# Compression of cached rows: one plain fp32 product in place of three fp32r products, transposed banks copied by two engines

**Profiler page.** The page is one execution under the profiler, slowest core; times in us unless marked ns, Lnnn a source line. Parts: engine busy times, 40 slices in busy tenths (PEclk is TensorE's granted clock), DMA queues, the critical chain, the costliest instruction groups (busy, mean ns, idle before and its releaser), DMA issues. The chain is left out here.

```text
span 2462.8 us, 38086 instructions
## 1 busy us (share of the span) xinstructions
PE 2159.2 (88%) x15542; PEld 1740.0 (71%) x15543; DVE 1315.7 (53%) x1913; ACT 1067.0 (43%) x1688; POOL 143.0 (6%) x176
## 2 busy tenths in 40 slices
PE   6986997799976898888878887699999999999997
PEld 4765996699954675577644454588778787787876
DVE  4125233444313465326733231488888888788885
ACT  3112321333213455224442330267666766667664
POOL 5001140000003100100000000000000000000000
PEclk8997998899988888856889998799999999999998
DMA  5100002554285542203024323489999999999993
GB/s 196 69 1 18 20 21 91 171 165 154 76 254 218 201 158 68 33 1 137 1 111 171 155 110 69 144 288 355 337 319 321 335 329 338 329 324 332 326 338 114
DMA packets 309634, 443.24 MB, mean 180 GB/s; under 512 B 60855, under 2 KB 273031, under 8 KB 306256
## 3 DMA queue, kind: packets, MB, share of 16 engines
q1 hardware_dynamic: 305706, 373.53, 46.1%
q0 software_dynamic: 3456, 67.11, 6.7%
q10 hardware_dynamic: 294, 0.11, 0.0%
HBM read 435.35 MB, written 13.67 MB: 182 GB/s over the span
## 5 line engine op out<-in xcount | busy, mean ns | idle before, releaser
L2763 DVE TENSOR_TENSOR moe.w_gate_up_lo<-mw.w_gate_up,moe.w_gate_up_hi 128x2048 fp32r<-128x2048 f32 x176 | 402.6, 2291 | 121.5 <-ACT moe.w_gate_up_hi L2696 121.3
L2696 ACT CAST moe.w_gate_up_hi<-mw.w_gate_up 128x2048 fp32r<-128x2048 f32 x176 | 335.7, 1909 | 161.5 <-PE moe.b L1050 161.5
L1048 PE MATMUL moe.b<-moe.w_gate_up_hi,moe.x_block_hi 128*128 128x512 f32 x704 | 277.3, 394 | 0.0
L1050 PE MATMUL moe.b<-moe.w_gate_up_hi,moe.x_block_lo 128*128 128x512 f32 x704 | 275.5, 391 | 0.0
L1049 PE MATMUL moe.b<-moe.w_gate_up_lo,moe.x_block_hi 128*128 128x512 f32 x704 | 275.1, 391 | 0.0
L2702 ACT CAST moe.w_down_hi<-mw.w_down 128x1024 fp32r<-128x1024 f32 x176 | 185.2, 1052 | 94.6 <-PE moe.b L1050 79.1
L2763 DVE TENSOR_TENSOR moe.w_down_lo<-mw.w_down,moe.w_down_hi 128x1024 fp32r<-128x1024 f32 x176 | 208.1, 1218 | 18.0 <-ACT moe.w_down_hi L2702 18.0
L1048 PE MATMUL moe.b<-moe.w_down_hi,moe.hidden_t_hi 128*128 128x512 f32 x352 | 148.6, 422 | 21.2 <-issue 18.8
L1050 PEld LDWEIGHTS moe.b<-moe.w_gate_up_hi,moe.x_block_lo 128*128 128x128 f32 x704 | 132.7, 188 | 28.5
L1048 PEld LDWEIGHTS moe.b<-moe.w_gate_up_hi,moe.x_block_hi 128*128 128x128 f32 x704 | 133.1, 189 | 26.3
L1049 PEld LDWEIGHTS moe.b<-moe.w_gate_up_lo,moe.x_block_hi 128*128 128x128 f32 x704 | 133.0, 189 | 26.2
(11 more groups left out here) (615 smaller groups left out, 4187.0 us busy)
## 6 DMA issues: line engine op xcount, KB each, us to landing
mw.w_gate_up<-in_moe_w_gate SPq DMA_DIRECT2D x176, 512.0 KB, 5.9
mw.w_gate_up<-in_moe_w_up SPq DMA_DIRECT2D x176, 512.0 KB, 7.2
mw.w_down<-in_moe_w_down SPq DMA_DIRECT2D x176, 512.0 KB, 6.0
rin.w_rkv<-in_rw_w_rkv SPq DMA_DIRECT2D x3, 4096.0 KB, 18.2
ffn.w<-in_ffn_w_gate SPq DMA_DIRECT2D x11, 1024.0 KB, 5.4
ffn.w<-in_ffn_w_up SPq DMA_DIRECT2D x11, 1024.0 KB, 8.0
ffn.w<-in_ffn_w_down SPq DMA_DIRECT2D x10, 1024.0 KB, 6.0
out_win_kv_sample<-in_state_win_kv SPq DMA_DIRECT2D x1, 8128.0 KB
```

Of the source, the lines that this page charges most:

```text
L1048: nc.tensor.matmul(out, w_hi, x_hi, start=start, stop=False)
L1050: return nc.tensor.matmul(out, w_lo, x_hi, start=False, stop=stop)
L2696: nc.scalar.copy(gu_hi[:, j % HR], M.wgu[:, j % M.RGU]).then_inc(gu_high, 1)
L2763: return nc.vector.tensor_tensor(out, x, high, ALU.subtract)
```

**Old kernel.**

| what | value |
|---|---|
| time, median of 3 runs | 2461.19 us (2452.08 to 2462.34) |
| profiled execution, its own time | 2464.63 us |
| profiled execution, span | 2462.8 us |
| busy in the span: PE / DVE / ACT | 2159.2 / 1315.7 / 1067.0 us |
| window 775 to 972 us (the compression): PE / DVE / ACT busy | 171.26 / 112.19 / 107.48 us |
| granted TensorE clock, 785 to 800, 800 to 835, 835 to 870 us | 0.87, 0.90, 0.67 |
| granted TensorE clock, 870 to 905, 905 to 940, 940 to 960 us | 0.94, 0.95, 1.00 |

**Task.**

```python
kc = rmsnorm(compress(rows[..., 0, :, :], cmp_pe[0], cmp_w1[0], cmp_w2[0]), k_norm_g0)
vc = compress(rows[..., 1, :, :], cmp_pe[1], cmp_w1[1], cmp_w2[1])
# 8 sequences of 2048 cached rows, 4 heads of 64 features, and the 256 prompt rows
```

**Patch.** The weights are copied in fp32, keys' half by ScalarE and values' half by VectorE. In each step ScalarE copies the first turned bank and VectorE the second, both in fp32, and TensorE makes two plain fp32 products (one for each half of the partitions) in place of six fp32r ones. The ring of transposed rows has six entries in place of four. The prompt's products change likewise.

```diff
-        RING, NBAT = 4, NB // 2
-        XH, XL = (s.sb(n, [P, RING, 512], F32R) for n in ("rows_t_hi", "rows_t_lo"))
+        RING, NBAT = 6, NB // 2
+        X = s.sb("rows_t", [P, RING, 512])
-        w1h, w1l = (s.sb(n, [P, 2, SUB, P], F32R) for n in ("w1_hi", "w1_lo"))
+        taps_w = s.sb("w1_kept", [P, 2, SUB, P])
...
 # TensorE, wait_free and products
-                        pe.wait_ge(low, nth[e] + 1)
+                        for r in range(2):
+                            pe.wait_ge(copied[r], nth[e] + 1)
...
-                    for n, (w, m) in enumerate(((w1h, hi), (w1h, lo), (w1l, hi))):
-                        for g2 in range(2):
-                            f = slice(HD * g2, HD * g2 + HD)
-                            last = nc.tensor.matmul(acc[2 * x + g2][:, :], w[f, x, (s_ - g2) % SUB], m[f, :],
-                                                    start=(s_ == 0 and n == 0), stop=(s_ == SUB - 1 and n == 2))
+                    for g2 in range(2):
+                        f = slice(HD * g2, HD * g2 + HD)
+                        last = nc.tensor.matmul(acc[2 * x + g2][:, :], taps_w[f, x, (s_ - g2) % SUB], X[f, t % RING, :],
+                                                start=(s_ == 0), stop=(s_ == SUB - 1))
...
 # TensorE, prompt_products
-                            last = product(nc, pair[e % 2][x][:, 0:HD], w1h[:, x, 2 * c], w1l[:, x, 2 * c], hi[:, cs], lo[:, cs],
-                                           c == 0, c == DC - 1)
+                            last = nc.tensor.matmul(pair[e % 2][x][:, 0:HD], taps_w[:, x, 2 * c], X[:, t % RING, HD * c:HD * c + HD],
+                                                    start=(c == 0), stop=(c == DC - 1))
...
 # ScalarE
-                nc.scalar.copy(w1h[:, :, :, :], w1[:, :, :, :]).then_inc(w_high, 1)
+                nc.scalar.copy(taps_w[:, 0], w1[:, 0]).then_inc(w_ready, 1)
...
-                    for r in range(2):
-                        last = nc.scalar.copy(part_of(XH, e, r), turned_of(e, r))
-                    last.then_inc(high, 1)
+                    nc.scalar.copy(part_of(e, 0), turned_of(e, 0)).then_inc(copied[0], 1)
...
 # VectorE
-                dve.wait_ge(w_high, 1)
-                nc.vector.tensor_tensor(w1l[:, :, :, :], w1[:, :, :, :], w1h[:, :, :, :], ALU.subtract).then_inc(w_ready, 1)
+                dve.wait_ge(K.cmp_in, 16 * CMP_LOADS)
+                nc.vector.tensor_copy(taps_w[:, 1], w1[:, 1]).then_inc(w_ready, 1)
...
-                    dve.wait_ge(high, t + 1)
+                    dve.wait_ge(turned, t + 1)
...
-                    for r in range(2):
-                        last = nc.vector.tensor_tensor(part_of(XL, e, r), turned_of(e, r), part_of(XH, e, r), ALU.subtract)
-                    last.then_inc(low, 1)
+                    nc.vector.tensor_copy(part_of(e, 1), turned_of(e, 1)).then_inc(copied[1], 1)
```

More of the change, by code:

```diff
@@ L1379, in stage_compress @@
         zp_in = s.sem("prompt_rows_in")
-        setup, biased, w_high, w_ready = s.sem("setup"), s.sem("biased"), s.sem("w1_high"), s.sem("w1_ready")
+        setup, biased, w_ready = s.sem("setup"), s.sem("biased"), s.sem("w1_kept")
         pchain, taps_ready = s.sem("pool_step"), s.sem("pe_products_ready")
-        turned, high, low, used = s.sem("turned"), s.sem("rows_high"), s.sem("rows_low"), s.sem("rows_used")
+        turned, copied, used = s.sem("turned"), [s.sem("rows_copied_act"), s.sem("rows_copied_dve")], s.sem("rows_used")
         shifted, summed, silu = s.sem("later_half_moved"), s.sem("halves_added"), s.sem("silu")
@@ L1403, in accumulated, with part_of @@
             return pair[STEPS.index(("prompt",)) % 2][x][f, 0:HD].rearrange("p (n a q) -> p q a n", a=2, q=2)[:, g2, :, first:first + n]
-        def part_of(X, e, r):
+        def part_of(e, r):
             x = X[:, nth[e] % RING]
@@ L1454, in _ @@
                     if k == PIECES:
-                        pool.wait_ge(w_ready, 1)
+                        pool.wait_ge(w_ready, 2)
                         pool.wait_ge(biased, 1)
@@ L1522, in products @@
                     t = nth[e]
-                    pe.wait_ge(high, t + 1)
-                    pe.wait_ge(low, t + 1)
+                    for r in range(2):
+                        pe.wait_ge(copied[r], t + 1)
                     if i and s_ == 0:
                         pe.wait_ge(summed, 2 * ORDER.index(i - 1) + 1 + x)
-                    hi, lo = XH[:, t % RING], XL[:, t % RING]
-                    for n, (w, m) in enumerate(((w1h, hi), (w1h, lo), (w1l, hi))):
-                        for g2 in range(2):
-                            f = slice(HD * g2, HD * g2 + HD)
-                            last = nc.tensor.matmul(acc[2 * x + g2][:, :], w[f, x, (s_ - g2) % SUB], m[f, :],
-                                                    start=(s_ == 0 and n == 0), stop=(s_ == SUB - 1 and n == 2))
+                    for g2 in range(2):
+                        f = slice(HD * g2, HD * g2 + HD)
+                        last = nc.tensor.matmul(acc[2 * x + g2][:, :], taps_w[f, x, (s_ - g2) % SUB], X[f, t % RING, :],
+                                                start=(s_ == 0), stop=(s_ == SUB - 1))
                     last.then_inc(used, 1)
@@ L1539, in prompt_products @@
                         t = nth[e - 2 + x]
-                        hi, lo = XH[:, t % RING], XL[:, t % RING]
                         for c in range(DC):
-                            cs = slice(HD * c, HD * c + HD)
-                            last = product(nc, pair[e % 2][x][:, 0:HD], w1h[:, x, 2 * c], w1l[:, x, 2 * c], hi[:, cs], lo[:, cs],
-                                           c == 0, c == DC - 1)
+                            last = nc.tensor.matmul(pair[e % 2][x][:, 0:HD], taps_w[:, x, 2 * c], X[:, t % RING, HD * c:HD * c + HD],
+                                                    start=(c == 0), stop=(c == DC - 1))
                         last.then_inc(used, 1)
@@ L1566, in _ @@
                 pe.wait_ge(biased, 1)
-                pe.wait_ge(w_ready, 1)
+                pe.wait_ge(w_ready, 2)
                 for e, step in enumerate(STEPS):
```

**Effect.** The edit saved 0.82% of the run time.

The changed kernel takes 2439.59 us (median of 5 runs, 2436.64 to 2442.11), against 2461.19 us (2452.08 to 2464.23) before. The ratio is 0.9918, with a 95% interval of 0.9895 to 0.994. In a later comparison it was 0.9900 (0.988 to 0.9919). It is faster by 0.8 to 1.0%; 2467 us was forecast.

The account below looks back on a forecast made before the run. The prediction took the TensorE, ScalarE and VectorE chain to bound the steady compression step, and TensorE alone after the change. Steps +18, setup -6, prompt products -3, batch ends -3 gave +6 us: 2467 us, range 2450 to 2484.

Parts of the forecast that it names:

- The steady step: Steady compression loop: a step grows from 1.00 to 1.12 us, 15 us more over 128 steps, about 18 with lower-clock steps.
- The wait of 0.20 us in each step: Steady compression loop: TensorE waits 0.20 us per step until VectorE's subtraction frees the banks; the change removes this wait.
- The setup: Before the first product: weights' cast (3.60 us) then subtraction (4.43 us) become two side-by-side half copies, about 2 us; 6 us go.
- The prompt products: Compression stage: 48 prompt products become 16, with two records each instead of three; about 3 us saved.
- The batch ends: Ends of batches in the compression stage: less loaded ScalarE and VectorE shorten them by perhaps 3 us.
- The clock: Compression loop: some steps run at the lower clock, where the difference doubles, raising 15 us more to about 18 us.
- the other outcome: Compression stage: TensorE without waits keeps the higher clock, loop loses nothing, about 2450 us; faster by over 0.5% had 0.18.

**Why the prediction missed.**

Of the 22.5 us between the two spans, 14.1 lie in the compression stage and 5.0 in the prompt's attention later on, where TensorE's granted clock was 0.79 instead of 0.72; the rest is spread in small differences. The forecast had put +6 us on the compression stage and nothing elsewhere, so about 20 us of its error lie in that stage.

**The steady step: right in kind, a little small.** The prediction made a step 1.12 us against 1.00, over 128 steps 15 us more. It is 1.157 us against 1.002 (medians over the steps, from one step's transposes to the next), 0.155 x 128 = 19.8 us more at the full clock. A pair of plain products takes 0.91 us, four times the 0.23 us from the second fp32r pair of a step to the third. The Trainium skill, FP8 and Floating Point Precision, section TensorE Precision Notes, says that true fp32 takes four passes through the array; these two durations agree.

**The wait of 0.20 us in each step was no gain to be had.** The prediction counted the chain of ScalarE and VectorE as part of what bounds the step, with a wait of 0.20 us for VectorE's subtraction. With fp32r products and side-by-side copies, the rows' low part left out, the step stayed at 1.00 us: the wait stood in the weight loads' row while the products before were still running.

**The setup: right.** Six microseconds were forecast; the first product starts 9.3 us into the stage before and 3.0 us after, and with the old setup alone put back the stage was 6.1 us longer.

**The prompt products: half of what was forecast.** Three microseconds were to go with fewer products. Their stretch fell from 9.4 us at a granted clock of 0.56 to 3.7 us at 1.00; 9.4 x 0.56 is 5.3 us of full clock, so 1.6 us went with the products and the rest with the clock.

**The batch ends: too small.** Three microseconds were allowed. TensorE's idle time between the first product and the end of the last batch's rows fell from 14.5 to 4.5 us: about 6.6 us of it at the changes of batch, the rest after the bias product of batch 0 and beside the prompt's rows, for which nothing had been put down. There the products that hide the chain in the steady loop are missing, and cast, subtraction and wait stand in the open: 2.11 us at the end of batch 0, 0.95 us after.

**The clock: the step that failed.** The prediction let some steps run at the lower clock "where the difference doubles", 3 us more, as if that number of steps stayed, and in its sum put the gain from a TensorE that waits less at nothing. It did not stay: time at half clock in the stage fell from about 55 to about 15 us. What that is worth is (1 - granted clock) times TensorE's busy time, summed over the stretches from the first product to the last batch's end: 19.0 us before and 3.1 us after, so about 16 us came back where 3 us more had been put down. The prediction had this as the other outcome ("a TensorE without waits keeps the higher clock"), at 2450 us and as a less likely one; but there the loop was to lose nothing, and its steps lost 19.8 us. The sum now reads: +19.8 for the steps, -1.6 for the prompt products, -10.0 idle, about -16 for the clock, -6.3 setup, about -14, against -14.1 measured.

**The main cause of the outcome** is the shorter copying between transposes and products, which takes away stalls of TensorE and, with them, time at half clock. With side-by-side copies and no subtraction, fp32r products and setup as before (the rows' low part, what rounding to fp32r cuts off, left out; the ring of six entries as in the change), the stage took 174.7 us in place of 196.9, and the kernel 0.9888 of its time before. Plain products under that (setup still old) made it 188.9 us, 14.2 more; the new setup took 6.1 off again, 182.8 us. Plain products alone, with the old chain and setup, made the stage 202.1 us and the kernel no faster (0.9994, 0.9973 to 1.0015). The shorter copying is so worth 22.2 us with fp32r products and 13.2 us with plain ones. Of the 13.2, 3.9 belong to the second copying engine, as the changed kernel with ScalarE alone copying took 186.7 us; by the difference about 9 us belong to the missing subtraction (estimate). The whole kernel's time is too coarse to show the 8.1 us by which the stage of the change is longer than that with fp32r products and the old setup: 0.9888 (0.9861 to 0.9916) of the time before with those, 0.9918 and 0.9900 with the change, and the intervals overlap. What plain fp32 is good for here is that no low part of the rows has to be made; as products they cost time.

**Why the clock held** is shown only in part. Before, the granted clock was 0.50 through the wait of the setup and up to 789.0 us, and again from 812.9 to 819.7, 840.2 to 850.4, 857.3 to 874.3 and 928.9 to 932.3 us, after stalls of 1.68, 2.11, 0.78 and 1.28 us; but from 886.6 to 896.0 us it was 1.00 with three stalls of 0.75, 1.28 and 0.54 us. So a stall alone does not tell whether the clock falls. Side-by-side copies alone brought the half-clock time from 55 to 31 us with far less idle time (4.8 us); plain products alone brought it to 28 us with the idle time hardly changed (14.1 us). So fewer stalls and more work between the stalls each go with a better clock, and neither is the whole. The Trainium skill, TensorE: Matmul & The Clock Gate, section A second HAM failure mode: psum-queue depth-cycling, tells of a kernel in which short idles between groups of matmuls sent the clock back and forth between its two levels; the stage before, with stalls of 0.5 to 2.1 us and stretches at a granted clock of 0.56 to 0.89, agrees. Its steady loop had 1.00 in spite of a wait in each step, as products were still running in that wait.

Open is the 5.0 us in the prompt's attention: two traces of the kernel before gave 136.7 and 144.0 us there, two of the changed kernel 131.7 both times; whether the change causes any of it is not shown.

**What to carry to other kernels.**

A chain that is hidden in the steady loop can still stand in the open at every batch end and setup, as it did here; sum TensorE's idle time and the granted clock by stretches there before trusting the steady step. When a change shortens such stalls, take the half-clock time as something that may go away, not as a fixed number of slow steps, and price it as a case of its own. Test the parts apart: here one part gained 22 us of the stage and another gave 14 back.

**What the runs showed of the hardware.**

- Two plain fp32 products on the two row halves, both over all 128 columns of the array, ran side by side in the changed kernel: each leaves two records, the two products' first records start 0.04 us apart and last 0.65 us each, and the pair takes 0.91 us at 512 columns. That is near the 0.86 us of a pair in an earlier stage whose halves also use separate columns.
- A stage's length and clock can repeat: two executions of each kernel gave the same length to 0.1 us (196.9 and 196.8, 182.8 and 182.8 us) at the same granted clock (0.86 and 0.96), while the prompt's attention of the same kernel took 136.7 and 144.0 us.
- A rounding copy to fp32r costs VectorE and ScalarE as much as a plain copy: 0.42 and 0.37 us for 128x256 out of PSUM in both forms.
